# Reordered VectorE and TensorE work in three branches of a hybrid decoder trunk

**Profile.** The page is one execution under the profiler, slowest core; times in us unless marked ns, Lnnn a source line. Parts: engine busy times, 40 slices in busy tenths (PEclk is TensorE's granted clock), DMA queues, the critical chain, the costliest instruction groups (busy, mean ns, idle before and its releaser), DMA issues.

```text
span 1957.8 us, 39154 instructions
## 1 busy us (share of the span) xinstructions
PE 1897.9 (97%) x16478; PEld 1826.2 (93%) x16478; DVE 1239.7 (63%) x2166; ACT 909.2 (46%) x1319; POOL 421.3 (22%) x709
## 2 busy tenths in 40 slices
PE   6999999999999999999999999999999999999996
PEld 5999998999999999999999999999999999999996
DVE  8654558777676665666777776776555655544544
ACT  5534435555454444545555565563334333433442
POOL 6678778788200000000000000001000000000000
PEclk9999999999999999999999999999999999999998
DMA  6776765555545454536444544545555453555542
GB/s 265 277 277 243 263 210 186 167 194 177 183 155 182 145 182 141 187 118 211 158 147 142 173 149 146 174 142 174 199 191 169 154 187 132 204 173 165 171 167 84
DMA packets 91519, 350.61 MB, mean 179 GB/s; under 512 B 11760, under 2 KB 12160, under 8 KB 87760
## 3 DMA queue, kind: packets, MB, share of 16 engines
q1 hardware_dynamic: 76896, 280.53, 42.6%
q0 software_dynamic: 11568, 47.50, 6.9%
q10 hardware_dynamic: 2880, 20.09, 2.7%
HBM read 321.15 MB, written 26.92 MB: 178 GB/s over the span
## 4 chain that ended last, share of the span: by engine, by line
PE 83%; DVE 10%; ACT 3%; issue 3%; DMA 0%; SPq 0%; ACTq 0%; DVEq 0%
PE ps L1640 82%; DVE w_lo L1057 3%; DVE g_X L1051 2%; ACT g_t L584 1%; DVE g_X L1057 1%; ACT w_hi L584 1%; ACT L584 1%; ACT g_X L584 0%; DVE g_X L1060 0%; DMA raw<-in_w 0%; DVE acc L1063 0%; DVE g_prod L1051 0%; DVE g_prod L1360 0%; PE ps L1953 0%; DVE acc L1054 0%
## 5 line engine op out<-in xcount | busy, mean ns | idle before, releaser
L1640 PE MATMUL ps<-h_hi,w_hi 128*128 128x288 f32 x2960 | 886.9, 300 | 18.1 <-DVE w_lo L1057 11.0
L1057 DVE TENSOR_TENSOR w_lo<-raw,w_hi 128x1024 fp32r<-128x1024 f32 x522 | 652.9, 1264 | 359.1 <-ACT w_hi L584 356.0
L1640 PE MATMUL ps<-h_hi,w_lo 128*128 128x288 f32 x2960 | 876.0, 296 | 0.0
L1640 PE MATMUL ps<-h_lo,w_hi 128*128 128x288 f32 x2960 | 871.4, 295 | 3.9 <-DVE h_lo L1057 3.9
L584 ACT ACTIVATE w_hi<-raw 128x1024 fp32r<-128x1024 f32 x522 | 547.6, 1055 | 529.9 <-PE ps L1640 511.4
L1640 PEld LDWEIGHTS ps<-h_hi,w_hi 128*128 128x128 f32 x2960 | 557.9, 188 | 33.1 <-issue 30.9
L1640 PEld LDWEIGHTS ps<-h_lo,w_hi 128*128 128x128 f32 x2960 | 558.7, 189 | 4.4 <-DVE h_lo L1057 4.4
L1640 PEld LDWEIGHTS ps<-h_hi,w_lo 128*128 128x128 f32 x2960 | 558.8, 189 | 0.7
L1640 PE MATMUL ps<-br_hi,w_hi 128*128 128x288 f32 x640 | 193.6, 303 | 7.0 <-DVE w_lo L1057 5.5
L1640 PE MATMUL ps<-br_hi,w_lo 128*128 128x288 f32 x640 | 189.6, 296 | 0.0
L1640 PE MATMUL ps<-br_lo,w_hi 128*128 128x288 f32 x640 | 189.6, 296 | 0.0
(11 more groups left out here) (376 smaller groups left out, 2297.9 us busy)
## 6 DMA issues: line engine op xcount, KB each, us to landing
raw<-in_w SPq DMA_DIRECT2D x522, 512.0 KB, 4.0
w_scratch<-st_wide POOLq DMA_DIRECT2D x72, 128.0 KB, 3.6
a_w<-w_scratch POOLq DMA_DIRECT2D x8, 1152.0 KB, 7.1
acc<-in_kc ACTq DMA_DIRECT2D x4, 2048.0 KB, 8.0
vc<-in_vc ACTq DMA_DIRECT2D x4, 2048.0 KB, 10.1
c_S<-in_gla POOLq DMA_DIRECT2D x4, 1024.0 KB, 6.8
out_gla_s<-c_S POOLq DMA_DIRECT2D x4, 1024.0 KB, 5.2
h_S<-in_hgrn POOLq DMA_DIRECT2D x8, 512.0 KB, 4.0
```

The source lines that it names most:

```text
L1057: return dve.tensor_tensor(out, a, b, ALU.subtract)
L1640: return pe.matmul(out, a, b, start=start, stop=stop)
```

**Starting point.**

- median of 3 runs: 1958.84 us (1956.25 to 1961.09)
- profiled execution, its own time: 1959.55 us
- its span in the profile: 1957.8 us
- TensorE matmul (PE) busy: 1897.9 us, 97%
- VectorE (DVE) busy: 1239.7 us, 63%
- ScalarE (ACT) busy: 909.2 us, 46%
- GpSimd (POOL) busy: 421.3 us, 22%
- DMA, mean rate: 179 GB/s
- granted TensorE clock, share of full speed: 0.994

**Reference program.**

```python
h = rmsnorm(x, norm_pre[l])
p = split_cols(h @ w_in[l])
oa = s5_branch(p["a_x"], ...)                       # A: diagonal complex state space
ob = hgrn2_branch(p["b_q"], p["b_f"], p["b_i"], ..) # B: 8 heads, chunked gated linear attention
oc = gla_branch(p["c_q"], p["c_k"], p["c_v"], p["c_r"], ..)  # C: 4 heads, the same with a low-rank gate
od = rglru_branch(p["d_x"], ...)                    # D: causal conv, two gates, a scan
oe = mem_attend(p["e_q"], mk, mv)                   # E: 4-head attention into 256 memory tokens
branches = stack([oa * silu(p["a_g"]), ob * silu(p["b_g"]), oc * silu(p["c_g"]),
                  od * silu(p["d_g"]), oe * silu(p["e_g"])])
pb = einsum("ntcw,cwd->ntcd", branches, w_branch[l])
gate = sigmoid(h @ w_merge[l]).reshape(n, t, 5, D_MODEL)
x = x + rmsnorm(einsum("ntcd,ntcd->ntd", gate, pb) @ w_out[l], norm_post[l])
```

**Change tried.** Four places are changed, with the same arithmetic in another order.

- B's heads, VectorE: the low part of unit u0+10 is made between products 3 and 4 instead of after all of them; that of u0+13 before the attention instead of after it.
- D's first head: the tanh and the opening of its gate, and the weighing of E's branch block 0, stand earlier on ScalarE and VectorE.
- D's second head: in the stream E's gate block 3 goes ahead of dg 1 and ahead of the head's two gate matmuls.
- C: the first head's block ck 0 goes ahead of the matmul of the low-rank gate; and in all four heads the turning of the first half of the values no longer waits for the second half.

```diff
-    order += [("dg", 0), ("bE", 0), ("bE", 1), ("dx", 1), ("bE", 2), ("dg", 1), ("gE", 3), ("bE", 3)]
+    order += [("dg", 0), ("bE", 0), ("bE", 1), ("dx", 1), ("bE", 2), ("gE", 3), ("dg", 1), ("bE", 3)]
...
@@ ScalarE, D's heads
-                before = END["bE", 2 * i] if i else END["dg", 0]
+                before = (END["dg", 0], END["gE", 3])[i] if i < 2 else END["bE", 2 * i]
...
                 upto(before + 4)
                 if i == 0:
                     act.wait_ge(S("d_halved"), 1)
+                    wait_block(act, "dg", 0)
+                    f(d_th[:], out_of(("dg", 0)), ACT.Tanh, "d_th", scale=0.5)
...
                 f(d_t[:], d_L[:], ACT.Tanh, "d_t", scale=-1.0)
+                if i == 1:
+                    gate("E", 3)
                 upto(after + 3)
-                wait_block(act, "dg", i)
-                f(d_th[:], out_of(("dg", i)), ACT.Tanh, "d_th", scale=0.5)
+                if i:
+                    wait_block(act, "dg", i)
+                    f(d_th[:], out_of(("dg", i)), ACT.Tanh, "d_th", scale=0.5)
...
-                if i:
+                if i >= 2:
                     gate("E", 2 * i + 1)
@@ VectorE, D's heads
+            def opened(i):
+
+                key = ("dg", i)
+                dve.wait_ge(S("d_th"), i + 1)
+                sg(stt(d_gate[:], d_th[:], 1.0, out_of(key), ALU.add, ALU.mult), frees(key))
...
-                before = END["bE", 2 * i] if i else END["dg", 0]
+                before = (END["dg", 0], END["gE", 3])[i] if i < 2 else END["bE", 2 * i]
...
                 upto(before + 4)
+                if i == 0:
+                    opened(0)
...
                 sg(stt(d_t[:], d_r[:], 1.0, d_t[:], ALU.add, ALU.mult), "d_s")
+                if i == 0:
+                    dve.wait_ge(S("kv_stored"), 128)
+                    weigh("E", 0)
                 upto(after + 3)
-                dve.wait_ge(S("d_th"), i + 1)
-                key = ("dg", i)
-                sg(stt(d_gate[:], d_th[:], 1.0, out_of(key), ALU.add, ALU.mult), frees(key))
+                if i:
+                    opened(i)
...
-                if i == 0:
-                    dve.wait_ge(S("kv_stored"), 128)
-                    weigh("E", 0)
                 upto(after + 5)
@@ VectorE, B's heads
-                keys_and_queries((0, 1, 2, 3, 4, 5, 6))
+                keys_and_queries((0, 1, 2, 3))
+                upto(u0 + 10)
+                keys_and_queries((4, 5, 6))
                 end_keys_and_queries()
                 upto(u0 + 12)
                 silu(8 + i + 1, ("hg", i), vals[3][:, 0])
+                upto(u0 + 13)
                 attention(i, 1)
                 upto(u0 + 14)
@@ TensorE, D's heads
                     branch("E", 2 * i)
+                    if i == 1:
+                        gate("E", 3)
...
                     h("dg", i)
-                    gate("E", 2 * i + 1)
+                    if i >= 2:
+                        gate("E", 2 * i + 1)
@@ TensorE, turn_values
-                wait_taken(pe, *key)
+                if nv == 1:
+                    wait_taken(pe, *key)
+                else:
+                    wait_taken(pe, key[0], key[1] - 1)
...
                 for v in range(nv):
+                    if v:
+                        wait_taken(pe, *key)
@@ TensorE, C's heads
                 if i == 0:
+                    h("ck", 0)
                     pe.wait_ge(S("g_params"), 48)
                     wait_taken(pe, "cr", 0)
...
                 sg(mm(ps[:, 7, 0:T], g_wu[:, i], g_r[:]), "c_z")
-                h("ck", i)
+                if i:
+                    h("ck", i)
```

**After the run.** Run time went down by 1.2%.

| | before | after |
|---|---|---|
| median | 1958.62 us (1956.25 to 1961.09, 4 runs) | 1933.64 us (1933.06 to 1937.05, 4 runs) |
| span of the profiled execution | 1957.8 us | 1931.3 us |
| TensorE busy / not busy in it | 1897.9 / 59.9 us | 1891.2 / 40.1 us |

The ratio of after to before is 0.9876, with a 95% interval of 0.9859 to 0.9893: 25.0 us by the medians, some 21 to 28 us by the interval. The same instructions run (16478 matmuls in both), so all of it is time in which TensorE stood or ran slowly.

A forecast was written before the change was run, and what follows sets the result against it. TensorE was taken to bound the kernel, so only its waits counted: 16.5 us in B, 3.0 in D and 1.0 in C, sum 20.5 us and a little more for the emptied matmul stream, giving 1937 us, range 1932 to 1944.

The forecast's parts named there:

- TensorE bounds the kernel, so only its waits can be won: Whole kernel: TensorE is busy 1897.9 of 1957.8 us, so moved instructions matter only where it stands still.
- B's two waits go away whole: B's eight heads: all 16.5 us in 16 waits, two a head, for VectorE's late low weights are won.
- The two waits stand by themselves: B's heads, theory of the single-move runs: moving one low part leaves the other wait at 0.69 or 1.54 us a head.
- The delayed products cost nothing: B's heads: products delayed by one unit, about 1.2 us, are read by TensorE only after the whole gate block.
- the slower outcome: B's heads: delayed products release the pairs, each head pays 1.2 us and keeps its waits, about 1968 us; slower 0.02.
- D gives 3.0 us: D's first heads: of 4.8 us of waits, 3.0 us are won after giving back about 1.8 us.
- C gives 1.0 us: C's four heads: 1.0 us is won in all, after some new wait for the later decay chain.

**Why the prediction was right, and where its terms were off.**

The main cause of the 25.0 us is B's two late low weights. TensorE stood twice in each of eight heads for VectorE's low weights, 16.5 us in all, and the two moved instructions took every one of these waits away: a head's period fell from 55.12 to 52.42 us, and over the eight heads, the first of which had waited less, this gave 20.3 us out of 26.5 us between the two profiled spans. With these two moves alone the kernel took 1940.1 us against 1959.2 before; with the D and C moves alone, and B left as it was, 1954.9 us. The two gains, 19.1 and 4.4 us, make 23.5 of the 25.0 us.

- **TensorE bounds the kernel, so only its waits can be won: right.** TensorE was busy for 97% of the span before and 98% after, and the part not busy fell from 59.9 to 40.1 us.
- **B's two waits go away whole: right, and undersized.** The forecast took the 16.5 us of idle time, with a little more for the emptied stream. The measured price of a wait is larger than its idle time by 0.21 and 0.25 us: moving the first low part alone shortened a head by 1.75 us where the idle time was 1.54, and moving the second alone by 0.94 us where it was 0.69. The trace shows where this lies. In the stream a matmul starts every 0.13 us though each is shown as 0.29 us long, and idle time counts only from the shown end of the last one, 0.16 us late. The first matmul behind the gap starts 0.21 us ahead of the next instead of 0.13, which is 0.08 us more. That is about 3.8 us over the eight heads (20.3 - 16.5); the forecast's terms sum to 20.5 us and its 1937 us allowed some 1.3 us more, so it held about a third of this. The Trainium skill, "TensorE: Matmul & The Clock Gate", section "Step-by-step: what each phase is for", says that in a stream of matmuls the drain of one overlaps the fill of the next, and that an isolated one can't hide its drain. The trace agrees in the direction, as each wait cost 0.21 or 0.25 us more than its idle time; how much of that is the drain no run here shows.
- **The two waits stand by themselves: right.** With one low part moved, the other wait stayed at 0.69 and 1.53 us.
- **The delayed products cost nothing: right.** They were finished 7.9 us before TensorE read them in the kernel before, and with the delay of 1.14 us, and TensorE 1.8 us earlier, still 5.0 us before. So the slower outcome, pairs released by late products at about 1968 us, would have needed 5.0 us more of delay in a head; no wait for the products shows in the trace after.
- **D gives 3.0 us: too much, it gave 1.9.** The forecast named two of the new waits, for the second unit of E's gate block and for a bank behind the convolution; they came to 1.0 and 0.3 us. It missed a third: in D's third head TensorE waits 1.0 us for a bank that VectorE frees by weighing E's branch block 3. Of 4.8 us of waits 2.3 remained. These sizes are those of one execution each: in three other kernels whose D heads are those of before, the waits came to 4.8, 5.8 and 6.3 us, and with the D and C moves alone 3.1 us remained.
- **C gives 1.0 us: too little, it gave 1.5.** The waits for the second half of the values fell from 0.5 to 0.2 us in each of four heads, the one for the low-rank input went, and the new one for the later decay chain was 0.2 us.
- **2.7 us had no term in the forecast, and most of it is the clock.** Behind B's last head the profiled execution before ran TensorE at a mean clock of 0.62 for 9 us, and the one after did not; by the same matmuls in both this cost about 3.1 us. New waits at the start of the A branch took 1.2 us of it back, and 0.8 us came in the output projection, where the cause is open. B's waits need not bring such a fall: with the D and C moves alone the 16.4 us of waits in B were all there, and the clock behind them was 1.00 in the profiled execution. Whether the change has a part in the clock is open, as its mean was 0.9954 over 14 runs of kernels with the D and C moves and 0.9945 over 27 of kernels without, some 1.8 us by an estimate from these means.

**What to carry to other kernels.**

On an engine that is busy 97% of the time, list its few waits, and look at the releaser's timeline just before each: if the releaser does something that nobody waits for, or idles, the late piece can be moved there for nothing. Before moving, measure the room of what is pushed back (here 7.9 us against a delay of 1.14, and 5.0 left afterwards). Value a wait of a pipelined matmul stream as its idle time and some 0.2 us more, as measured here, and in a tightly filled stretch expect a removed wait to leave a smaller one on the next buffer, as in D.

**What the runs showed of the hardware that was not expected.**

The granted clock fell from its full level (1.00, 2.4 GHz) to half (1.2 GHz) for a few microseconds at places that differ from one kernel's profiled execution to another's. It was 0.62 in 1340 to 1349 us before, 0.61 in 306 to 310 and 0.66 in 320 to 324 us with B's two moves alone, 0.70 in 320 to 324 us with the second of them alone, and 0.66 in 338 to 343 us with the D and C moves alone. In mid-kernel it did not fall in the kernel after, nor with the first of B's moves alone. In the first case TensorE had been busy for 9.31 of the 10 us ahead of it, with B's two moves for 12.67 of the 16 us ahead of 306. What brings it down here was not settled. Each such fall took 1.2 to 3.4 us of full clock, as much as the whole D or C move. So for gains of this size the period of a repeated stage was the sharper measure: from B's third head on it agreed to 0.03 us from head to head, while runs of one kernel spread over 7 us.
